# The six means of squares of an encoder layer: one fp32 product each, or two fp32r products of a split sum

## The edit

The sum of squares is split as the other operands are: ScalarE copies it to fp32r (`sq_hi`, or `sum_parts(b)[0]` in the tail), VectorE subtracts to get the lower part, and TensorE adds two fp32r products with an fp32r copy of the matrix `ones`. In `project` the copy stands in ScalarE's program behind the eight squares of its block, the difference in VectorE's behind the seven adds. In the tail the last block's mean, its Ln and Exp, and one load of `x1f` move to later steps of the MLP loop. The core of the diff (left out are declarations and the renumbered semaphore counts):

```diff
-        ADDS = KD - 1
+        ADDS = KD
...
+            act.wait_ge(ones_in, 32)
+            act.activation(ones_r[:], ones[:], ACT.Copy)
             for b in range(NBLK):
                 if b == 2:
                     act.wait_ge(summed, NBLK)
                     high(0, 32)
-                    act.wait_ge(x_mean, 1)
+                    act.wait_ge(sq_added, ADDS)
                 for k in range(KD):
                     square(b, k)
+                if b == 2:
+                    act.wait_ge(x_mean, 1)
+                act.wait_ge(sq_added, b * ADDS + KD - 1)
+                act.activation(sq_hi[:, b % 2], sq_sum[:, b % 2], ACT.Copy).then_inc(sum_hi, 1)
             for b in range(NBLK):
                 act.wait_ge(x_mean, b + 1)
...
             for b in range(NBLK):
                 for k in range(1, KD):
                     add_square(b, k)
+                dve.wait_ge(sum_hi, b + 1)
+                dve.tensor_tensor(sq_lo[:, b % 2], sq_sum[:, b % 2], f32(sq_hi[:, b % 2]),
+                                  ALU.subtract).then_inc(sq_added, 1)
                 if b == 1:
                     low(0, 3)
...
                 pe.wait_ge(sq_added, ADDS * (b + 1))
-                pe.matmul(mean[:, MEAN_BANK[b]], ones[:], sq_sum[:, b % 2], start=True,
+                pe.matmul(mean[:, MEAN_BANK[b]], ones_r[:], sq_hi[:, b % 2], start=True, stop=False)
+                pe.matmul(mean[:, MEAN_BANK[b]], ones_r[:], sq_lo[:, b % 2], start=False,
                           stop=True).then_inc(x_mean, 1)
...
-                    if at == -13:
+                    if at == (-9, -13)[h]:
...
+            def high_sum(b):
+                act.wait_ge(sq_step, b * (KD + 2) + KD + 3)
+                act.activation(sum_parts(b)[0], rs[:], ACT.Copy).then_inc(sq_ready, 1)
...
+                if b < LAST:
+                    high_sum(b)
...
-                if t == 10:
+                if t == 6:
+                    mixed_lo.wait(act, 28)
+                    high_sum(LAST)
+                if t == 13:
                     mixed_lo.wait(act, 28)
                     act.wait_ge(mean_done, NBLK)
                     act.activation(rs2, ps[:, MEAN], ACT.Ln, bias=eps[:, 0:1]).then_inc(ln_done, 1)
...
+            def low_sum(b):
+                dve.wait_ge(sq_ready, (b + 1) * (KD + 1))
+                sum_hi, sum_lo = sum_parts(b)
+                dve.tensor_tensor(sum_lo, rs[:], f32(sum_hi), ALU.subtract).then_inc(sq_step, 1)
...
+                if b < LAST:
+                    low_sum(b)
...
+                if t == 7:
+                    low_sum(LAST)
...
-                pe.wait_ge(sq_step, (b + 1) * (KD + 1) + 2)
-                pe.matmul(ps[:, MEAN], ones[:], rs[:], start=True, stop=True).then_inc(mean_done, 1)
+                pe.wait_ge(sq_step, (b + 1) * (KD + 2) + 2)
+                pe.matmul(ps[:, MEAN], fore.ones_r[:], sum_parts(b)[0], start=True, stop=False)
+                pe.matmul(ps[:, MEAN], fore.ones_r[:], sum_parts(b)[1], start=False, stop=True).then_inc(mean_done, 1)
...
-                    if t == 7:
+                    if t == 10:
                         mean_square(LAST)
```

More of the change, by code:

```diff
@@ L232, in __init__ @@
         self.ones = sb("t_ones", [P, P])
+        self.ones_r = sb("t_ones_r", [P, P], F32R)
         self.quotient = sb("a_quotient", [P, 4, BLK])
@@ L401, in project @@
         wf = sb("s_wf", [P, 2, G])
+        ones_r = sb("p1_ones_r", [P, P], F32R)
         bb_in = qn[:].rearrange("p s (g c) -> p s g c", g=G)
@@ L415, in project @@
         x_sq = sem("p1_x_sq")
-        sq_added = sem("p1_sq_added")
+        sq_added, sum_hi = sem("p1_sq_added"), sem("p1_sum_hi")
         x_mean = sem("p1_x_mean")
@@ L426, in project @@
         stored = st.u_v
-        hmean_set = sem("p1_hmean_set")
         hsq_ready = sem("p1_hsq_ready")
@@ L639, in pair @@
                     act.wait_ge(ones_in, 32)
-                    act.activation(hmean[:], hmean_in[:], ACT.Copy).then_inc(hmean_set, 1)
+                    act.activation(hmean[:], hmean_in[:], ACT.Copy)
                 if behind and not own:
@@ L938, in head_mean @@
                 if isinstance(i, int) and i == 1 and k < -4:
-                    pe.wait_ge(hmean_set, 1)
                     pe.wait_ge(ln_done, NBLK)
@@ L2082, in tail, with sum_parts @@
         rs2 = st.stage[1][:, 0:BLK]
+        third_flat = third[:].rearrange("p k n -> p (k n)")
+        def sum_parts(b):
+            if b < NBLK - 1:
+                return a_hi[0][:, KD - 1], a_lo[0][:, KD - 1]
+            return third_flat[:, 0:BLK], third_flat[:, BLK:2 * BLK]
         relu = {(0, 1): st.stage[1][:, BLK:BLK + QN], (1, 1): st.stage[1][:, BLK + QN:BLK + 2 * QN],
@@ L2479, in _ @@
                 act.wait_ge(eps_set, 1)
+                if b == 0:
+                    act.activation(fore.ones_r[:], ones[:], ACT.Copy)
                 for m in range(KD):
@@ L2495, in _ @@
                         act.wait_ge(x1_ready, b * KD + m + 3)
-                        act.wait_ge(sq_step, b * (KD + 1) + m + 2)
+                        act.wait_ge(sq_step, b * (KD + 2) + m + 2)
                         act.activation(sgb[s][:], x1[:, m], ACT.Square).then_inc(sq_ready, 1)
@@ L2553, in _ @@
                         act.wait_ge(x1_ready, LAST * KD + m + 3)
-                        act.wait_ge(sq_step, LAST * (KD + 1) + m + 2)
+                        act.wait_ge(sq_step, LAST * (KD + 2) + m + 2)
                         act.activation(sgb[m % 2][:], x1[:, m], ACT.Square).then_inc(sq_ready, 1)
-                if t == 10:
+                if t == 6:
+                    mixed_lo.wait(act, 28)
+                    high_sum(LAST)
+                if t == 13:
                     mixed_lo.wait(act, 28)
@@ L2644, in add_squares @@
             def add_squares(m):
-                dve.wait_ge(sq_ready, LAST * KD + m + 1)
-                dve.wait_ge(sq_step, LAST * (KD + 1) + m + 3)
+                dve.wait_ge(sq_ready, LAST * (KD + 1) + m + 1)
+                dve.wait_ge(sq_step, LAST * (KD + 2) + m + 3)
                 dve.tensor_tensor(rs[:], rs[:], sgb[m % 2][:], ALU.add).then_inc(sq_step, 1)
+            def low_sum(b):
+                dve.wait_ge(sq_ready, (b + 1) * (KD + 1))
+                sum_hi, sum_lo = sum_parts(b)
+                dve.tensor_tensor(sum_lo, rs[:], f32(sum_hi), ALU.subtract).then_inc(sq_step, 1)
             def evict(t, nn):
@@ L2723, in _ @@
                     if b < LAST:
-                        dve.wait_ge(sq_ready, b * KD + m + 1)
-                        dve.wait_ge(sq_step, b * (KD + 1) + m + 3)
+                        dve.wait_ge(sq_ready, b * (KD + 1) + m + 1)
+                        dve.wait_ge(sq_step, b * (KD + 2) + m + 3)
                         dve.tensor_tensor(rs[:], rs[:], sgb[s][:], ALU.add).then_inc(sq_step, 1)
```

## The program it belongs to

```python
def rms_norm(x, gain):
    xf = x.astype(jnp.float32)
    xf = xf * lax.rsqrt(jnp.mean(xf * xf, axis=-1, keepdims=True) + EPS)
    return (xf * gain.astype(jnp.float32)).astype(x.dtype)

def encoder_layer(x, cos, sin, norm_mix, w_in, ...):
    xn = rms_norm(x, norm_mix)
    proj = xn @ w_in
    q, k, v, u, g_attn, g_ssm = jnp.split(proj, SPLIT_POINTS, axis=-1)
    ...                                   # attention and the state-space branch
    x = x + merged @ w_out
    h = rms_norm(x, norm_mlp)
    x = x + jnp.square(jax.nn.relu(h @ w_ff1)) @ w_ff2
    return x
```

## The kernel as it stood

| what | before |
|---|---|
| median of 3 runs | 2497.78 us (2495.03 to 2501.76) |
| profiled execution, its own time | 2496.11 us |
| span of the profile | 2494.3 us |
| TensorE busy | 2470.1 us, 99% of the span |
| VectorE, ScalarE, GpSimd busy | 1690.1, 1123.9, 1082.0 us (68%, 45%, 43%) |
| TensorE's share of the chain that ended last | 96% |
| mean granted TensorE clock | 0.999 |

### Profiler output for the unedited kernel

One profiled execution on the slowest core, in us unless ns is written; L12 is line 12 of the kernel. 1 busy time (PEld: TensorE's weight loads), 2 busy tenths in 40 slices (PEclk: granted clock), 3 DMA queues, 4 the chain that ended last, 5 costly groups with the idle time before them and its releaser, 6 DMA issues.

```text
span 2494.3 us, 37696 instructions
## 1 busy us (share of the span) xinstructions
PE 2470.1 (99%) x12320; PEld 2193.8 (88%) x12320; DVE 1690.1 (68%) x2349; ACT 1123.9 (45%) x1903; POOL 1082.0 (43%) x908
## 2 busy tenths in 40 slices
PE   8999999999999999999999999999999999999999
PEld 6888888888777777778888889999999999999999
DVE  7986688888788888886666786444445854444452
ACT  7554122221777777764434344333335343333341
POOL 0004664654567666754444423333333343333332
PEclk9999999999999999999999999999999999999999
DMA  5445233233553221244666653222222432222221
GB/s 186 173 160 178 83 99 88 82 94 85 146 126 81 47 65 44 45 132 148 194 207 198 211 179 125 68 68 68 68 68 81 140 136 68 68 68 68 68 68 68
DMA packets 160221, 271.29 MB, mean 109 GB/s; under 512 B 47184, under 2 KB 63056, under 8 KB 159952
## 3 DMA queue, kind: packets, MB, share of 16 engines
q1 hardware_dynamic: 160080, 269.46, 34.3%
HBM read 200.08 MB, written 59.24 MB: 104 GB/s over the span
## 4 chain that ended last, share of the span: by engine, by line
PE 96%; DVE 2%; DMA 1%; issue 1%; ACT 1%; SPq 1%; POOL 0%; DVEq 0%; ACTq 0%; POOLq 0%
PE banks L63 16%; PE banks L65 16%; PE banks L64 16%; PE banks L2878 6%; PE banks L2880 6%; PE banks L2881 6%; PE p_acc L63 3%; PE p_acc L65 3%; PE p_acc L64 3%; PE banks L1929 3%; PE banks L1882 3%; PE banks L1928 3%; PE banks L1877 3%; PE banks L1897 3%; PE banks L1876 3%; PE banks L1486 1%
## 5 line engine op out<-in xcount | busy, mean ns | idle before, releaser
L63 PE MATMUL banks<-block,t_whi 128*128 128x384 f32 (+1 forms) x1088 | 386.5, 355 | 1.9 <-issue 1.1
L65 PE MATMUL banks<-block,t_wlo 128*128 128x384 f32 (+1 forms) x1088 | 385.9, 355 | 0.0
L1727 POOL TENSOR_TENSOR a_plo<-a_p,a_phi 128x512 fp32r<-128x512 f32 x239 | 308.9, 1306 | 142.3 <-DVE a_phi L1845 134.2
L2659 DVE TENSOR_TENSOR f_x<-banks,f_x 128x384 f32<-128x384 f32 x256 | 142.6, 557 | 291.1 <-PE banks L65 285.7
L64 PE MATMUL banks<-block,t_whi 128*128 128x384 f32 (+1 forms) x928 | 331.9, 358 | 0.0
L2878 PE MATMUL banks<-block,t_whi 128*128 128x384 f32 x800 | 268.3, 335 | 3.4 <-DVE banks L2775 3.4
L2881 PE MATMUL banks<-block,t_wlo 128*128 128x384 f32 x800 | 267.7, 335 | 0.0
L2397 POOL TENSOR_TENSOR t_wlo<-t_wraw,t_whi 128x1024 fp32r<-128x1024 f32 x67 | 164.0, 2448 | 219.0 <-ACT t_whi L2418 219.0
L2880 PE MATMUL banks<-block,t_whi 128*128 128x384 f32 x768 | 257.1, 335 | 0.0
L2402 POOL TENSOR_TENSOR t_wlo<-a_quotient,t_whi 128x512 fp32r<-128x512 f32 x96 | 141.9, 1478 | 219.6 <-ACT t_whi L2433 219.6
L1772 ACT ACTIVATE a_p<-banks 128x512 f32<-128x512 f32 x320 | 190.7, 596 | 97.0 <-PE banks L1929 88.1
(11 more groups left out here) (326 smaller groups left out, 6343.2 us busy)
## 6 DMA issues: line engine op xcount, KB each, us to landing
t_wraw<-w_tail_t SPq DMA_DIRECT2D x136, 512.0 KB, 3.9
a_quotient<-w_tail_t SPq DMA_DIRECT2D x64, 512.0 KB, 3.8
block<-roped_scratch SPq DMA_DIRECT2D x144, 128.0 KB, 2.8
w_raw<-w_in_t SPq DMA_DIRECT2D x31, 512.0 KB, 3.8
proj_scratch<-s_gate SPq DMA_DIRECT2D x48, 256.0 KB, 2.0
t_graw<-proj_scratch SPq DMA_DIRECT2D x24, 512.0 KB, 3.9
p_sw<-p_qn SPq DMA_DIRECT2D x60, 128.0 KB, 2.1
roped_scratch<-p_r_hi SPq DMA_DIRECT2D x30, 256.0 KB, 2.2
```

The costliest lines, as they stand in the source:

```text
L63: pe.matmul(out, whi, xhi, start=start, stop=False)
L65: return pe.matmul(out, wlo, xhi, start=False, stop=stop)
L1727: pool.tensor_tensor(p_lo[s][:], p32[s][:], f32(p_hi[s][:]), ALU.subtract).then_inc(plo_pool, 1)
```

## Expected

TensorE, busy 99% of the span, was taken to set the end: 5.9 us of new waits less 2.4 saved gave about +3.5, so 2501.0 us (2495.5 to 2506.0); faster 0.03, same 0.85, slower 0.12.

## Timing with the edit

Run time stayed within half a per cent, up by 0.31%.

The kernel with the change takes 2505.26 us (median of 15 runs, 2501.33 to 2511.28), the kernel before 2496.84 us (15 runs): a ratio of 1.0031, 95% interval 1.0023 to 1.0040, or 7.7 us more (5.7 to 10.0).

The account below looks back on a forecast made before the run.

Parts of the forecast that it names:

- A mean costs 0.85 us, two fp32r products 0.46: 0.4 us six times.: Projection and tail, TensorE: two fp32r products replace one fp32 product at six means, saving 2.4 us in all.
- Waits of 0.5, 1.4 and 2.4 us at the three means.: Projection: TensorE waits for each block's split sum, late by ScalarE's copy and VectorE's difference; 0.5, 1.4 and 2.4 us.
- 0.8 us until the first bank is free and 0.8 us at the head means.: Projection's end: Ln and Exp, behind the third copy, free the first bank 0.8 us late; first head means wait 0.8 more.
- 5.9 of waits less 1.2: Projection: all new waits of TensorE together, 5.9 us, less 1.2 us saved at its three means.
- In the tail I see no new wait.: Tail's three means: the split hides behind whole products, so no new wait is added and the saving stays.

## Looking back

### Why the prediction was right in sum and wrong in parts

The prediction was 2501.0 us (2495.5 to 2506.0), 3.5 us more than before; measured were 7.7 us more, 2505.26 us, inside the range and a little past the 0.3% to which it gave 0.85 (as is the upper end of its range). The direction and the main mechanism were right, and the sum was too small by half.

**The main cause.** In the projection the split adds to VectorE's program, per block, a wait of 0.70 us for ScalarE's copy, the difference of 0.69 us and a wait of 0.34 us for squares that ScalarE could not begin while it stood at the copy. VectorE's period per block went from 5.6 to 7.2 us, and to 8.3 where the lower part of a weight tile lies between. TensorE needs 5.9 us per block there (5.45 for 24 products, 0.46 for the mean), so what hid behind TensorE before became what TensorE waits for at each block: 0.62, 0.94 and 3.20 us. From the last product ahead of the first mean to the end of the head means the stretch takes 26.08 us instead of 20.70, 5.4 of the 7.0 us between the two profiled executions. Counted from start to start, the three waits make 5.2 us of that and the time from the third mean to the head means, with the clock at half, 1.3; shorter first and second means and a wait less at the head means give 1.1 back. With the projection's means alone changed the kernel took 1.0023 of the time before (1.0012 to 1.0033); with the tail's alone 1.0006 (0.9996 to 1.0016).

Point by point:

- *"A mean costs 0.85 us, two fp32r products 0.46: 0.4 us six times."* The sizes were right: the two products of the last mean, which waits for nothing, start 0.23 us apart. The Trainium skill's page "FP8 and Floating Point Precision" (TensorE Precision Notes) says that true fp32 takes four passes through the array; the trace agrees, 0.85 us being close to four times the 0.23 us of an fp32r product. Taking the saving as won was the error. With the split made and waited for, but the mean by one fp32 product as before, the stretch was only 0.8 us longer than with two, not 1.2: behind a wait, part of what the product saves becomes wait.
- *Waits of 0.5, 1.4 and 2.4 us at the three means.* Measured 0.62, 0.94 and 3.20. The chain was followed rightly: the prediction had the split sums ready at 33.3, 40.6 and 49.0 us, and they were at 32.6, 39.8 and 48.1, in an execution that ran 0.85 us ahead of the one before. But the third wait was not ended by the difference. It was ended by ScalarE's Ln of block 1, done at 49.2: blocks 1 and 2 share one PSUM bank for their means, TensorE may write block 2's only when block 1's is read, and ScalarE reads it only behind the third copy, at which it stood for 2.56 us. The step that failed is the missing bank wait, 1.1 us. The prediction saw that Ln comes late, and put its price on other banks.
- *0.8 us until the first bank is free and 0.8 us at the head means.* Neither came: the head means stood back to back at 56.87, and the pair with the wait between them took 0.5 us less than before. What came in their place was the granted clock. Behind the 3.2 us wait it fell to half, 1.2 GHz, products followed each other by 0.43 us instead of 0.23, and from the third mean's start to the head means it took 7.63 us where it had taken 6.34 (45.48 to 51.82 before), 1.3 us more. The prediction did not count what a long wait does to the products after it. The Trainium skill's page "TensorE: Matmul & The Clock Gate" (HAM oscillation) describes, for idle times between groups of matmuls, throughput lost to the clock's falling and rising again; the trace agrees for this wait. That the projection's part came out near the 4.7 us which the prediction had for it (5.9 of waits less 1.2) is partly luck: 1.6 us of waits that did not come stood in for 1.3 us of clock that was not counted.
- *"In the tail I see no new wait."* Wrong, and the largest error of the sum: 1.2 us of gain were put down, and 1.4 us of loss came. 0.2 us of it lie at the first two means, where TensorE waits 0.28 us each for the difference and starts more slowly behind it, so that the mean costs 0.1 us more than before instead of 0.4 less. The other 1.16 us lie at the start of the MLP loop, and there it is the clock: behind a wait of 3.4 us that the kernel before has too, it was at half for 6.8 us instead of 3.4, which cost 1.5 us, less the 0.4 that the mean saves. That the change causes this is not shown. What the prediction overlooked shows where the clock did not fall, with the tail's means alone changed: ScalarE stood 2.24 us at the last block's copy, in a stretch where VectorE, which makes the adds it waits for, was busy 96% of the time. ScalarE's later copies then came late, TensorE waited 1.5 us for one of them and 1.1 us for VectorE behind that, and 1.43 us were lost. With that copy and its difference two steps later and the mean one step later, those waits and the loss were gone and the kernel stood at 0.9999 of the time before (0.9986 to 1.0012). In the whole change ScalarE stood just as long, but TensorE, at half clock, did not wait. The prediction looked at what the mean's own chain had to hide behind, and not at what ScalarE's program carries behind the copy.

Whether it is the length of the split that makes the projection's waits was tried with the same two products, the copies placed among the next block's squares, Ln of the first two blocks ahead of the third copy, and the difference on GpSimd: the loss in the stretch fell from 5.0 to 2.6 us though each difference took longer. So most of it is not length but how ScalarE and VectorE wait for each other and what VectorE has to do per block; these were changed together and are not told apart. What is left is the length of the split at the first mean, and VectorE's adds hindered by GpSimd. The Trainium skill's page "PSUM — Partial Sum Buffer" (Engine vs sequencer instructions) says that the queues of ScalarE, VectorE and GpSimd are strictly first in, first out; the trace agrees: the second block's first square starts at 31.77, right behind the copy, and with the copy placed later it started at 29.51, right behind the first block's squares.

What stays open: 1.15 us at the entry of attention, where the granted clock was at half twice in the profiled execution after and once in the one before. With the projection alone and with the tail alone changed the same passage, with one such stretch each, came out 0.4 and 0.1 us shorter than before, and with the copies among the squares, where the clock did not fall at all, 1.9 us shorter. It goes with the clock, and is not shown to belong to the change. Nor are the 0.85 us gained ahead of the first mean: in the two kernels with only the tail changed, where that part is as before, it came out 0.02 us longer and 0.82 us shorter. The difference of 7.0 us between the two profiled executions lies within the interval of the ratio, 5.7 to 10.0 us, so the rest up to 7.7 asks for no cause of its own.

### What to carry to other kernels

Before work is moved off the bound engine, set the period of each helper per block against that of the bound engine: VectorE's went from 5.6 to 7.2 us under TensorE's 5.9, and 0.4 us saved per mean bought waits of up to 3.2. An instruction that waits is priced by all that stands behind it in its engine's program; with the tail's means alone changed, the same copy went with a loss of 1.4 us at one step of the loop and with none two steps later. Follow every buffer of the changed step as well: here a shared PSUM bank, not the new operands, ended the longest wait.

### What the hardware showed that was not expected

- A wait of TensorE does not have one price by its length. Behind the 3.4 us wait at the start of the MLP loop, which all kernels have, the granted clock was at half for 3.4 us in the kernel before, for 6.8 us in the kernel after, and not at all with the tail's part alone; and a wait of 2.7 us, at the third mean when it was made by one fp32 product, was followed by half clock too.
- A difference on GpSimd with both inputs in SBUF and VectorE's adds delay each other: adds of 0.69 us took up to 1.79, and the difference 1.82 and 1.55 us where it met adds, 1.26 where VectorE stood idle. The Trainium skill's page "SBUF — State Buffer" (Who interferes with whom) says that a VectorE instruction with two SBUF inputs contends with a GpSimd instruction that reads SBUF; the trace agrees.
